# Seven half-block products for the second part's gate and up

## The diff under test

The four operand blocks of a chunk (gate and up weights, each cut in a first and a second half of the 8 feature blocks) and the four of the rows (two halves of the features x the two column halves) make a two by two block product. Before, it is 8 half-block products per chunk, each of 4 feature blocks x 3 products. Now it is 7, of sums and differences of the operands; POOL makes the four weight sums of every chunk and, once, the four row sums, and DVE adds the banks together through `gu_b` and `ge_b`. Weights of gate and up are loaded in buffers of their own (`wup`, `wgate`, one of each), their high and low halves go through a ring of 5. Down products of a chunk pair are laid between the products of the pair's successor, and their sums come from two banks in one DVE instruction. The loop over groups is unrolled. The first convolution tap moves from DVE to ACT, the copies of the state edges and tails to POOL. The first part's embedding gate, its norm's operands and its last norm's squares are made ahead of that MLP, and its last scaling and stores in the MLP's first chunks. The first part's embedding product is read by DVE straight from the bank. Some buffers lie elsewhere.

```diff
-            groups(pe, lambda g, s: pe_gate_up(pe, g, s), lambda g, s: pe_down(pe, g, s))
+            pe_gates_a(pe)
+            for f in range(FC):
+                pe_cycle(pe, f)
+            for f in (FC, FC + 1):
+                for j in range(4):
+                    pe_down(pe, f, j)
             pe_tail(pe)
...
+        def pe_gates_a(pe):
+            pe_ple_a(pe, 0)
+            pe_ple_a(pe, 1)
+            norm_ffn_b.pe_sums(pe)
+            pe_ple_a(pe, 2)
+            pe_ple_a(pe, 3)
+            norm_ffn_b.pe_bcast(pe)
...
+        def act_gates_a(act):
+            act.wait_ge(h_out, KC)
+            norm_ffn_b.square(act, KC - 1)
+            hi_of(act, OB + 10)
+            norm_ffn_b.act_root(act)
+            hi_of(act, OB + 11)
+            for m in range(KC):
+                act_sigmoid_a(act, m)
+                if m < 6:
+                    hi_of(act, OB + 12 + m)
+                if 1 <= m < 5:
+                    act_x_hi(act, m - 1)
+                if m:
+                    act_square_a(act, m - 1)
+                if m >= 3:
+                    act_op_hi(act, 0, m - 3)
+            act_square_a(act, KC - 1)
...
+        def dve_gates_a(dve, link):
+            norm_ffn_b.add(dve, KC - 1)
+            norm_ffn_b.dve_inverse(dve)
+            norm_ffn_b.dve_diag(dve)
+            lo_of(dve, OB + 10)
+            for k in range(4):
+                norm_ffn_b.dve_scale(dve, k)
+            lo_of(dve, OB + 11)
+            for m in range(KC):
+                dve_gate_a(dve, link, m)
+                if m == 0:
+                    for k in range(4, KC):
+                        norm_ffn_b.dve_scale(dve, k)
+                if m < 6:
+                    lo_of(dve, OB + 12 + m)
+                if 1 <= m < 5:
+                    dve_x_lo(dve, m - 1)
+                if m >= 2:
+                    norm_final_a.add(dve, m - 1)
+                if m >= 3:
+                    dve_op_lo(dve, 0, m - 3)
+            norm_final_a.add(dve, KC - 1)
...
+        def row_operand(i):
+            return {0: XR[:, FIRST_HALF, LEFT], 3: XR[:, SECOND_HALF, LEFT], 6: XR[:, SECOND_HALF, RIGHT]}.get(i) if i in (0, 3, 6) else X_sum[i][:, :, :]
...
+        def pool_operands(pool):
+            first_left, first_right = XR[:, FIRST_HALF, LEFT], XR[:, FIRST_HALF, RIGHT]
+            second_left, second_right = XR[:, SECOND_HALF, LEFT], XR[:, SECOND_HALF, RIGHT]
+            pool.wait_ge(w_used, KC)
+            norm_ffn_b.until(pool, norm_ffn_b.xn, KC // 2)
+            nc.gpsimd.tensor_tensor(X_sum[1][:, :, :], first_right, first_left, ALU.subtract).then_inc(x_sums, 1)
+            norm_ffn_b.until(pool, norm_ffn_b.xn, KC)
+            pool.wait_ge(x_sums, 1)
+            nc.gpsimd.tensor_tensor(X_sum[2][:, :, :], second_right, X_sum[1][:, :, :], ALU.subtract).then_inc(x_sums, 1)
+            pool.wait_ge(x_sums, 2)
+            nc.gpsimd.tensor_tensor(X_sum[5][:, :, :], second_left, X_sum[2][:, :, :], ALU.subtract).then_inc(x_sums, 1)
+            nc.gpsimd.tensor_tensor(X_sum[4][:, :, :], second_right, first_right, ALU.subtract).then_inc(x_sums, 1)
...
+        def weight_operand(i):
+            return {0: wup[:, FIRST_HALF], 3: wup[:, SECOND_HALF], 5: wgate[:, SECOND_HALF]}.get(i) if i in (0, 3, 5) else wsum[{1: 0, 2: 1, 4: 2, 6: 3}[i]][:, :, :]
...
+        def pool_sums(pool, f):
+            pool.wait_ge(gu_in, 32 * (f + 1))
+            if f:
+                pool.wait_ge(op_lo, PRODUCTS * f)
+            n = 4 * f
+            nc.gpsimd.tensor_tensor(wsum[0][:, :, :], wgate[:, FIRST_HALF], wgate[:, SECOND_HALF], ALU.add).then_inc(sums_set, 1)
+            pool.wait_ge(sums_set, n + 1)
+            nc.gpsimd.tensor_tensor(wsum[1][:, :, :], wsum[0][:, :, :], wup[:, FIRST_HALF], ALU.subtract).then_inc(sums_set, 1)
+            nc.gpsimd.tensor_tensor(wsum[2][:, :, :], wup[:, FIRST_HALF], wgate[:, FIRST_HALF], ALU.subtract).then_inc(sums_set, 1)
+            pool.wait_ge(sums_set, n + 2)
+            nc.gpsimd.tensor_tensor(wsum[3][:, :, :], wup[:, SECOND_HALF], wsum[1][:, :, :], ALU.subtract).then_inc(sums_set, 1)
...
+        def act_op_hi(act, f, i):
+            if f >= FC:
+                return
+            q = PRODUCTS * f + i
+            if q >= RING:
+                act.wait_ge(op_mm, q - RING + 1)
+            elif q == 3:
+                act.wait_ge(ga_mm, 6)
+            if i in (0, 3, 5):
+                act.wait_ge(gu_in, 32 * (f + 1))
+            else:
+                act.wait_ge(sums_set, 4 * f + {1: 1, 2: 2, 4: 3, 6: 4}[i])
+            nc.scalar.activation(W_hi[q % RING][:, :, :], weight_operand(i), ACT.Copy).then_inc(op_hi, 1)
...
+        def dve_op_lo(dve, f, i):
+            if f >= FC:
+                return
+            q = PRODUCTS * f + i
+            dve.wait_ge(op_hi, q + 1)
+            nc.vector.tensor_tensor(W_lo[q % RING][:, :, :], weight_operand(i), W_hi[q % RING][:, :, :].bitcast(f32), ALU.subtract).then_inc(op_lo, 1)
...
+        def product_bank(f, i):
+            return bank((f % 2, 3, 2, f % 2, 2, (f + 1) % 2, 3)[i])[:, 0:CB]
...
+        def pe_product(pe, f, i):
+            q = PRODUCTS * f + i
+            pe.wait_ge(op_lo, q + 1)
+            if f == 0:
+                pe.wait_ge(x_lo, i + 1)
+                if i == 0:
+                    pe.wait_ge(s_gate_a, KC)
+                if i == 1:
+                    pe.wait_ge(h_ple_a, 6)
+            if i == 0 and f:
+                pe.wait_ge(gate_set, 2 * f)
+            if i == 0 and f >= 2:
+                pe.wait_ge(act_mul, f - 1)
+            if i == 1 and f:
+                pe.wait_ge(u_sums, 3 * f)
+            if i == 2 and f:
+                pe.wait_ge(u_sums, 3 * f - 1)
+            if i == 3:
+                pe.wait_ge(u1_set, f + 1)
+            if i == 4:
+                pe.wait_ge(u_sums, 3 * f + 1)
+            if i == 5 and f:
+                pe.wait_ge(act_mul, f)
+            if i == 6:
+                pe.wait_ge(gate_set, 2 * f + 1)
+            first = i in (0, 1, 2, 5)
+            for k in range(KC // 2):
+                for t in range(3):
+                    w, x = (W_hi, W_lo, W_hi)[t][q % RING][:, k], (X_hi, X_hi, X_lo)[t][i][:, k]
+                    last = nc.tensor.matmul(product_bank(f, i), w, x, start=first and k == 0 and t == 0, stop=k == KC // 2 - 1 and t == 2,
+                                            skip_group_check=not first)
+            last.then_inc(op_mm, 1)
...
+        def pe_cycle(pe, f):
+            pe_product(pe, f, 0)
+            pe_product(pe, f, 1)
+            pe_product(pe, f, 2)
+            if f == 0:
+                norm_final_a.pe_sums(pe)
+            if f < FC - 1:
+                pe_down(pe, f, 0)
+            pe_product(pe, f, 3)
+            pe_product(pe, f, 4)
+            if f == 0:
+                norm_final_a.pe_bcast(pe)
+            pe_down(pe, f, int(f < FC - 1))
+            pe_product(pe, f, 5)
+            if f < FC - 1:
+                pe_down(pe, f, 2)
+            pe_product(pe, f, 6)
+            if f < FC - 1:
+                pe_down(pe, f, 3)
+            else:
+                for j in range(1, 4):
+                    pe_down(pe, f, j)
...
+        def act_cycle(act, f):
+            if f:
+                act_mlp_hi(act, f - 1)
+            if f == 0:
+                act_x_hi(act, 4)
+            act_first_copy(act, f)
+            act_op_hi(act, f, 5)
+            if f == 0:
+                act_x_hi(act, 5)
+                norm_final_a.act_root(act)
+            act_op_hi(act, f, 6)
+            if f == 0:
+                act_x_hi(act, 6)
+            act_op_hi(act, f + 1, 0)
+            act_down_hi(act, f + 1)
+            act_op_hi(act, f + 1, 1)
+            act_op_hi(act, f + 1, 2)
+            act_op_hi(act, f + 1, 3)
+            act_tap(act, f)
+            act_silu(act, f)
+            act_op_hi(act, f + 1, 4)
...
+        def dve_second_sum(dve, f):
+            u = gu_b[f % 2]
+            dve.wait_ge(op_mm, PRODUCTS * f + 3)
+            dve.wait_ge(u1_set, f + 1)
+            nc.vector.tensor_tensor(u[:, RIGHT], product_bank(f, 2), u[:, LEFT], ALU.add).then_inc(u_sums, 1)
...
+        def dve_third_sum(dve, f):
+            u = gu_b[f % 2]
+            dve.wait_ge(op_mm, PRODUCTS * f + 5)
+            dve.wait_ge(u_sums, 3 * f + 1)
+            nc.vector.tensor_tensor(u[:, LEFT], product_bank(f, 4), u[:, LEFT], ALU.add).then_inc(u_sums, 1)
...
+        def dve_gate_right(dve, f):
+            e, u, ps = ge_b[f % 2], gu_b[f % 2], product_bank(f, 1)
+            dve.wait_ge(u_sums, 3 * f + 2)
+            if f >= 2:
+                dve.wait_ge(tails_set, f - 1)
+            nc.vector.tensor_tensor(e[:, 2 + CB:2 + NBP], ps[:, 0:REST], u[:, 0:REST], ALU.add)
+            nc.vector.tensor_tensor(by_sample(e[:, 2 + NBP:], 6)[:, :, 2:6], by_sample(ps[:, REST:CB], DT), by_sample(u[:, REST:CB], DT),
+                                    ALU.add).then_inc(gate_set, 1)
...
```

(142 more changed lines are left out.)

703 lines of the change are left out of this document (319 added, 384 removed).

## What the kernel has to compute

```python
h = h + concatenate([y_a, y_b, y_c, y_d]) @ w_out
xn2 = rmsnorm(h, norm_ffn)
g_conv, new_ffn = causal_dwconv(ffn_buf, xn2 @ w_gate, conv_ffn)   # width 3, over rows
h = h + (silu(g_conv) * (xn2 @ w_up)) @ w_down                     # hidden width 2,816
gate = sigmoid(rmsnorm(h, norm_ple) @ w_ple_gate)
h = h + (p @ w_ple) * gate
y = rmsnorm(h, norm_final)
```

## The kernel as it stood

| | before |
|---|---|
| median of 3 runs | 1686.19 us (1683.64 to 1686.48) |
| span of the profiled execution | 1682.5 us |
| PE busy | 1602.2 us, 95% |
| DVE busy | 1119.4 us, 67% |
| ACT busy | 703.9 us, 42% |
| POOL busy | 240.7 us, 14% |
| PE's share of the chain that ended last | 49% |

### Profiler output for the unedited kernel

How to read it: one execution, slowest core, us unless ns; L and a number is a source line. 1 busy time by engine, 2 the same in 40 slices (tenths; PEclk the granted TensorE clock), 3 DMA queues, 4 the chain that set the end, 5 groups by cost and what they waited for, 6 DMA issues and landing times.

```text
span 1682.5 us, 26901 instructions
## 1 busy us (share of the span) xinstructions
PE 1602.2 (95%) x9331; PEld 1366.3 (81%) x9331; DVE 1119.4 (67%) x2430; ACT 703.9 (42%) x1351; POOL 240.7 (14%) x391
## 2 busy tenths in 40 slices
PE   7989998998899999999999999999999999999897
PEld 5978997973445555567888999899999999999897
DVE  6677866377787988877665555765555555557856
ACT  4544443354366755565444333422222222222642
POOL 0000000121333332463442010000000000000000
PEclk9999999999999999999999999999999999999998
DMA  6331222242434433323322242122212212222223
GB/s 220 122 100 51 77 72 75 81 154 66 154 107 132 139 118 100 91 74 117 93 87 81 76 151 76 62 81 76 74 64 75 75 62 75 75 65 91 89 76 116
DMA packets 53584, 158.32 MB, mean 94 GB/s; under 512 B 9776, under 2 KB 15408, under 8 KB 53472
## 3 DMA queue, kind: packets, MB, share of 16 engines
q1 hardware_dynamic: 38608, 121.37, 21.8%
q0 software_dynamic: 14864, 35.53, 6.9%
HBM read 147.10 MB, written 9.76 MB: 93 GB/s over the span
## 4 chain that ended last, share of the span: by engine, by line
PE 49%; DVE 4%; ACT 1%; issue 1%; DVEq 0%; ACTq 0%
PE ps L2242 26%; PE ps L2427 9%; PE ps L926 8%; PE ps L1696 1%; DVE wl L628 1%; ACT wh L621 1%; PE ps L1727 1%; PE ps L1650 1%; PE ps L1714 1%; DVE TN_b L742 1%; PE ps L1675 1%; PE ps L1676 1%; PE ps L2295 0%; DVE xl_b L752 0%; DVE Y_out_b L2800 0%
## 5 line engine op out<-in xcount | busy, mean ns | idle before, releaser
L621 ACT ACTIVATE wh<-wr 128x1024 fp32r<-128x1024 f32 x172 | 181.8, 1057 | 431.0 <-PE ps L2242 215.6
L628 DVE TENSOR_TENSOR wl<-wr,wh 128x1024 fp32r<-128x1024 f32 x172 | 210.3, 1223 | 222.1 <-ACT wh L621 221.7
L2242 PE MATMUL ps<-xh_b,wh 128*128 128x336 f32 x960 | 305.6, 318 | 7.4 <-DVE wl L628 3.3
L2242 PE MATMUL ps<-xl_b,wh 128*128 128x336 f32 x960 | 305.8, 319 | 0.0
L2242 PE MATMUL ps<-xh_b,wl 128*128 128x336 f32 x960 | 303.9, 317 | 0.0
L2242 PEld LDWEIGHTS ps<-xh_b,wh 128*128 128x128 f32 x960 | 181.5, 189 | 9.6 <-DVE wl L628 4.0
L2242 PEld LDWEIGHTS ps<-xh_b,wl 128*128 128x128 f32 x960 | 181.6, 189 | 0.3
L2242 PEld LDWEIGHTS ps<-xl_b,wh 128*128 128x128 f32 x960 | 181.3, 189 | 0.0
L926 PE MATMUL ps<-x_a,wr 128*128 128x384 f32 x384 | 145.6, 511 | 1.0 <-DVE H L1056 1.0
L926 PE MATMUL ps<-xh_a,wh 128*128 128x384 f32 x368 | 127.1, 345 | 3.2 <-ACT Z L971 2.6
L926 PE MATMUL ps<-xl_a,wh 128*128 128x384 f32 x368 | 126.2, 343 | 0.4 <-DVE H L1056 0.4
(11 more groups left out here) (447 smaller groups left out, 3186.9 us busy)
## 6 DMA issues: line engine op xcount, KB each, us to landing
wr<-in_weights SPq DMA_DIRECT2D x212, 512.0 KB, 3.4
pages<-in_d_pages POOLq DMA_DIRECT2D x64, 128.0 KB, 2.4
values<-in_d_pages POOLq DMA_DIRECT2D x64, 128.0 KB, 2.4
pages<-in_c_pages POOLq DMA_DIRECT2D x128, 32.0 KB, 2.1
H<-in_xT SPq DMA_DIRECT2D x8, 336.0 KB, 8.7
H<-in_xT POOLq DMA_DIRECT2D x8, 336.0 KB, 4.0
out_y<-Y_out_b SPq DMA_DIRECT2D x8, 336.0 KB, 2.4
H<-in_xT SPq DMA_DIRECT2D x8, 192.0 KB, 5.7
```

The source lines that it names most:

```text
L621: nc.scalar.activation(wh[:, slot], wr[:, slot], ACT.Copy).then_inc(w_hi, 1)
L628: nc.vector.tensor_tensor(wl[:, slot], wr[:, slot], wh[:, slot].bitcast(f32), ALU.subtract).then_inc(w_lo, 1)
L2242: last = nc.tensor.matmul(bank(first_bank + c)[:, 0:CB], w, x, start=k == 0 and t == 0, stop=k == KC - 1 and t == 2)
```

## A guess before measuring

The prediction took the matrix engine to bound the second part's MLP: 264 fewer products save 40.5 us, less about 8 us in chunks 0 and 1 and some 5 us for small waits and the seam, giving 1,659 us, range 1,647 to 1,678.

## Timing with the edit

New time over old: 0.9944, so faster.

The changed kernel took 1674.95 us (median of 6 runs, 1670.73 to 1677.18), the kernel before 1682.93 us beside it. The ratio is 0.9944, with a 95% interval of 0.9925 to 0.9962: 9.4 us faster by the ratio (8.0 between the medians), of the 40.5 us of matrix work that the change takes away. The profiled execution, of 1670.73 us, was the fastest of the six; its span is 13.4 us shorter than the span before. One execution of one experiment, the one that doesn't load the gate and up weights again, was slow (2573.99 us at a mean granted clock of 0.553) and is left out of its figures.

A forecast was written before the change was run, and what follows sets the result against it.

The forecast's parts named there:

- the limit and the size of the saving: Second part's MLP: matrix engine limits; a chunk falls from 22.1 to 20.2 us, 40.5 us over 22 chunks.
- the vector load fits in a steady chunk: Steady MLP chunks: the vector engine's load rises to about 15.9 us of 20.2, which fits.
- the terms given for it: Vector work per chunk: seven half splits 0.69 each, down split 1.22, taps 1.87, down adds 3.4, bank work 3.2, low part 0.85.
- a stretch put at nothing: First part's gate and last norm: claimed only to change place, with no time given for the move.
- GpSimd's sums stand beside the path: MLP chunks: GpSimd's four sums of 512 columns take about 8 us a chunk, beside the path.
- the way to a slower kernel: GpSimd's sums slow the vector engine or its queue waits; a chunk exceeds 22.1 us; 22.8 gives about 1,702; slower 0.07.
- chunks 0 and 1 give back about 8 us: Chunks 0 and 1, without down products: 12.9 us matrix work each against about 19 and 14 us vector work.
- The reason given: Chunks 0 and 1: three row splits and the last norm's eight scalings fall there, giving back about 8 us.
- small waits and the last seam: Small waits and the seam into the last products, where the matrix engine already idles 4.4 of 40 us: some 5 us.

## Looking back

### Why the prediction was right in the steady part and wrong in the sum

The prediction was 1,659 us, with a range of 1,647 to 1,678, and 0.9 for faster. The kernel was faster, at 1674.95 us against 1682.93 beside it, and inside the range, but the gain was 9.4 us by the ratio where 27 were forecast.

**Main cause.** The change takes 264 products, 40.5 us of matrix work, out of the second part's MLP and gets nearly all of it where down products lie between the seven; but it gives 27 us back, most of it in front of that MLP and in its first three chunks, where the vector engine and not the matrix engine sets the pace. Two things were shown. GpSimd's four row sums slow vector instructions with two SBUF inputs up to five times (0.56 to 2.87 us), and cost 10.6 us: with them left out the stretch in front of the MLP took 54.1 us, not 64.7, and the kernel 1660.0 us (14.9 under the changed one by the medians; what goes beyond the 10.6 is not explained). And chunks 0 to 2 take 62.0 us for 46.0 us of products, held by a vector queue in fixed order, a single buffer for the gate and up weights, and extra vector work: with all three eased they took 50.8 us.

**Right: the limit and the size of the saving.** The prediction had the matrix engine busy in all of the stretch at full clock, so that a chunk falls from 22.1 to 20.2 us. Chunk 3 took 20.4 us, and the matrix engine was busy for all 100 us of a steady window.

**Right: the vector load fits in a steady chunk.** 15.9 us were forecast, though the terms given for it add up to 15.4; 15.4 were busy in chunk 3, and 79.4 of 100 us in a steady window, which is 16.1 a chunk of 20.3. Splits of weight sums took 0.87 us on average, where the same instruction takes 0.68 while GpSimd rests; the matrix engine stayed busy all the same.

**Wrong: a stretch put at nothing.** The prediction said that the first part's gate and last norm only change place, and had no term for them. This is the largest miss. Placed in front of the MLP, that gate came to share the vector engine with the second part's norm, the row splits and GpSimd's sums: 64.7 us for 41.6 us of matrix work, a loss of 23.1 us. Before, the same work lost 12.9 us, 8.2 in front of the MLP and 4.7 in the gate behind it. So 10.2 us came to it. The move by itself is not what cost them: with GpSimd's row sums left out the loss was 12.5 us, no more than before; 6.0 of them are a wait for the norm's sums.

**Wrong: GpSimd's sums stand beside the path.** Their duration was sized and their effect on the neighbour was not. The prediction named the slowing only as the way to a slower kernel, and looked for it in the steady chunks. It struck in front of them, where instructions of 1,344 columns run for 3.3 to 4.0 us. With the same sums made by the vector engine itself the kernel took 1668.8 us (ratio 0.9907), 4.1 us less in that stretch, although that engine then does 6.2 us more.

**Mis-sized: chunks 0 and 1 give back about 8 us.** Chunks 0, 1 and 2 lost 2.0, 6.4 and 7.6 us, 16.0 together, where the first products before had lost 2.8: 13.2 us were added. In front of the second product of chunks 1 and 2 the matrix engine waited 10.0 us in all for the vector queue of the chunk before. The reason given, three row splits and eight scalings, was worth 3.8 us when left out alone. The forecast compared the load of one engine with that of another, and left out the loops: the second product of the next chunk needs a bank that the vector queue frees behind the convolution, and the next weights can only be loaded once the old ones are split. Opening one loop only showed the other: the three chunks took 1.6 us less with the bank freed earlier, 0.6 with the gate and up weights not loaded again (as much as two traces of the same code differ), and 4.8 with both. GpSimd's weight sums also stretch the vector queue of chunks 0 and 1 by about 2.4 us each; no run took that away, and its share is open. Of the 4.8 us that stay with all three eased, 1.5 are the small products of the first part's last norm.

**The terms of the sum.** Forecast: 40.5 us less 8 for the first chunks, less 5 for small waits and the last seam. Measured in the two traces: 40.5 less 27.2, which is 10.2 in front, where nothing was forecast, 13.2 in chunks 0 to 2, and 3.8 in the rest of the MLP. That gives the 13.3 us between the profiled executions. The medians lie 8.0 us apart, as the median of the changed kernel is 4.2 us over its profiled execution; the two longest executions show a mean granted clock of 0.972 and 0.973, the profiled one 0.977, and what they lose stays open, as no trace here shows one of them. That the time lies in the range of 1,647 to 1,678 all the same is owed to the range's width and not to the sum.

### What to carry to other kernels

When a change lowers the work of the limiting engine, redo the balance for every stretch where the mix differs, the first and last rounds above all: here the steady rounds had 4 us of slack per chunk on the vector engine (16.1 of 20.3 us busy), and the rounds without down products had none (13.9 and 14.7 us busy for 12.9 us of matrix work). For those rounds trace each loop through an in-order queue and each single buffer, not only the busy sums; two loops of about equal length hide each other (1.6 and 0.6 us alone, 4.8 together), so an experiment that opens one of them proves little. And before giving sums to GpSimd, look which vector instructions with two SBUF inputs will run beside them: here four such sums cost 10.6 us, and 6.5 when the vector engine made them.

### What was not expected of the hardware

GpSimd's subtractions of 1,344 float32 columns took 3.3 to 4.0 us, and vector instructions beside them with two SBUF inputs grew from 0.56 to 2.87, from 1.22 to 4.08 and from 1.55 to 4.42 us, while those with one input in a bank kept 0.54 to 0.56 us. And one wait cost more than its length: behind the 6.0 us for which the matrix engine stood idle for the norm's sums its clock was granted at its lower level, 1.2 GHz (0.51 of full from 1050.5 to 1054.3 us), and products of 384 columns started 0.32 us after each other instead of 0.17, as these lines of its timeline show:

```profile
1048.13 2.40 PE L715 MATMUL ps<-ones,TR_b 128*112 128x1 f32 x12 [5.96 <-DVE TR_b L703]
...
1051.50 0.52 PE L2366 MATMUL ps<-ph_a,wh 128*128 128x384 f32 x1
1051.82 0.52 PE L2366 MATMUL ps<-ph_a,wl 128*128 128x384 f32 x1
1052.14 0.52 PE L2366 MATMUL ps<-pl_a,wh 128*128 128x384 f32 x1
```
